# The pooled branch's running sums on GpSimd instead of VectorE, in a two-layer hybrid decoder step

### What is the reference?

```python
def pool_mixer(u, pool_buf, pos0, w_grp, scale):
    ...
    u_ext = jnp.concatenate([pool_buf.astype(u.dtype), u], axis=1)
    uf = u_ext.astype(jnp.float32)
    cs = jnp.pad(jnp.cumsum(uf, axis=1), ((0, 0), (1, 0), (0, 0)))
    pos = pos0 + jnp.arange(T)
    outs = []
    for gi, w in enumerate(POOL_WINDOWS):
        c0, c1 = gi * POOL_GD, (gi + 1) * POOL_GD
        wsum = cs[:, P + 1:P + 1 + T, c0:c1] - cs[:, P + 1 - w:P + 1 - w + T, c0:c1]
        cnt = jnp.minimum(pos + 1, w).astype(jnp.float32)[None, :, None]
        outs.append(wsum / cnt - uf[:, P:, c0:c1])
    pooled = jnp.stack(outs, axis=2).astype(u.dtype)
    y = jnp.einsum('btgc,gcd->btgd', pooled, w_grp).reshape(B, T, D_POOL) * scale
    return y, u_ext[:, u_ext.shape[1] - P:]

def trunk_layer(h, pos0, past, q_block, wbuf, lw, ffn):
    z = h @ lw['w_in'] + lw['b_in']
    glu_in, q, kv_c, kv_s, kv_w, gate, u_pool = jnp.split(z, IN_SPLITS, axis=-1)
    ...
    y_conv, conv_new = conv_module(glu_in, conv_buf, ...)
    y_pool, pool_new = pool_mixer(u_pool, pool_buf, pos0, lw['pool_w'], lw['pool_scale'])
    mix = jnp.concatenate([y_conv, o_att, y_pool], axis=-1) @ lw['w_out'] + lw['b_out']
    h = layer_norm(ALPHA * h + mix, lw['ln1_g'], lw['ln1_b'])
    h = layer_norm(ALPHA * h + ffn(h), lw['ln2_g'], lw['ln2_b'])
```

### Which lines change?

The block of pooled-branch instructions leaves VectorE's stream, where it stood between the last tap with what follows it and the centering, and enters GpSimd's, after the stores of the states. GpSimd starts it when ScalarE has written p1, and signals TensorE by the same semaphore. The fused multiply and subtract of VectorE becomes a tensor_scalar and a tensor_tensor. VectorE goes from its last tap and four small copies straight to the centering.

```diff
--- before.py
+++ after.py
@@ -560,6 +560,10 @@
             done(nc.gpsimd.memset(CBD[:, :], 0.0))
             done(nc.gpsimd.memset(QA[:, NKV * GRP * SEQ:], 0.0), qz_zeroed)
             pool.wait_ge(consts_in, 32)
+
+            def samples(ap):
+                return ap.rearrange("p (b n) -> p b n", b=NB)
+
             for l in range(DEPTH):
 
                 pool.wait_ge(states_in, 16 * 5 * (l + 1))
@@ -572,6 +576,30 @@
                     pool.dma_start(a["out_pool_p"][l, c], ext[:, c, SEQ:EP]).then_inc(out_state, 16)
                     pool.dma_start(a["out_pool_s"][l, c],
                                    ext[:, c, EP:].rearrange("p (b n) -> p b n", b=NB)[:, :, TB:ES]).then_inc(out_state, 16)
+                pool.wait_ge(ln_out, ln_done("lm" if l == 0 else "lm2"))
+                done(nc.gpsimd.memset(ext[:, :, 0:PW - 1], 0.0))
+                done(nc.gpsimd.tensor_copy(win_a[:, :, 0:1], ext[:, :, 0:1]))
+                done(nc.gpsimd.tensor_tensor(win_a[:, :, 1:], ext[:, :, 1:], ext[:, :, 0:EXT - 1], ALU.add))
+                done(nc.gpsimd.tensor_copy(win_b[:, :, 0:2], win_a[:, :, 0:2]))
+                done(nc.gpsimd.tensor_tensor(win_b[:, :, 2:], win_a[:, :, 2:], win_a[:, :, 0:EXT - 2], ALU.add))
+                done(nc.gpsimd.tensor_copy(win_a[:, 1, 0:4], win_b[:, 1, 0:4]))
+                done(nc.gpsimd.tensor_tensor(win_a[:, 1, 4:], win_b[:, 1, 4:], win_b[:, 1, 0:EXT - 4], ALU.add))
+                done(nc.gpsimd.tensor_tensor(win_b[64:P, 1, 8:], win_a[64:P, 1, 8:], win_a[64:P, 1, 0:EXT - 8], ALU.add))
+                done(nc.gpsimd.tensor_copy(win_b[0:64, :, :], win_a[0:64, :, :]))
+                for c in range(2):
+                    inv = CON_[:, CON["invw"] + c:CON["invw"] + c + 1]
+                    done(nc.gpsimd.tensor_scalar(pooled[:, c, 0:SEQ], win_b[:, c, PW - 1:EP], inv, None, ALU.mult))
+                    done(nc.gpsimd.tensor_scalar(samples(pooled[:, c, SEQ:]), samples(win_b[:, c, EP:])[:, :, PW - 1:], inv, None, ALU.mult))
+                done(nc.gpsimd.tensor_tensor(pooled[:, :, 0:SEQ], pooled[:, :, 0:SEQ], ext[:, :, PW - 1:EP], ALU.subtract))
+                for c in range(2):
+                    done(nc.gpsimd.tensor_tensor(samples(pooled[:, c, SEQ:]), samples(pooled[:, c, SEQ:]),
+                                                 samples(ext[:, c, EP:])[:, :, PW - 1:], ALU.subtract))
+
+                first = pooled[:, :, 0:PW]
+                invt = CON_[:, CON["invt"]:CON["invt"] + 2 * PW].rearrange("p (c n) -> p c n", c=2)
+                done(nc.gpsimd.tensor_tensor(first, win_b[:, :, PW - 1:2 * PW - 1], invt, ALU.mult))
+                done(nc.gpsimd.tensor_tensor(first, first, ext[:, :, PW - 1:2 * PW - 1], ALU.subtract), pooled_ready)
+
                 if l == 0:
 
                     pool.wait_ge(z_full, ZI[f"fu1.{NFC - 1}"] + 1)
@@ -1088,31 +1116,6 @@
                     free_z(V.tensor_scalar(cct[HD:P, c, :], ps[:, 0:NBLK, 1], SM[0:HD, 40:41], None, ALU.add))
 
                 blocks(0)
-                dve.wait_ge(ln_out, ln_done("lm" if l == 0 else "lm2"))
-                done(V.memset(ext[:, :, 0:PW - 1], 0.0))
-                dve.wait_ge(states_in, 16 * 5 * (l + 1))
-                dve.wait_ge(z_free["act"], freed(f"p1.{l}"))
-                done(V.tensor_copy(win_a[:, :, 0:1], ext[:, :, 0:1]))
-                done(V.tensor_tensor(win_a[:, :, 1:], ext[:, :, 1:], ext[:, :, 0:EXT - 1], ALU.add))
-                done(V.tensor_copy(win_b[:, :, 0:2], win_a[:, :, 0:2]))
-                done(V.tensor_tensor(win_b[:, :, 2:], win_a[:, :, 2:], win_a[:, :, 0:EXT - 2], ALU.add))
-                done(V.tensor_copy(win_a[:, 1, 0:4], win_b[:, 1, 0:4]))
-                done(V.tensor_tensor(win_a[:, 1, 4:], win_b[:, 1, 4:], win_b[:, 1, 0:EXT - 4], ALU.add))
-                done(V.tensor_tensor(win_b[64:P, 1, 8:], win_a[64:P, 1, 8:], win_a[64:P, 1, 0:EXT - 8], ALU.add))
-                done(V.tensor_copy(win_b[0:64, :, :], win_a[0:64, :, :]))
-                for c in range(2):
-                    inv = CON_[:, CON["invw"] + c:CON["invw"] + c + 1]
-                    done(V.scalar_tensor_tensor(out=pooled[:, c, 0:SEQ], in0=win_b[:, c, PW - 1:EP], scalar=inv,
-                                                     in1=ext[:, c, PW - 1:EP], op0=ALU.mult, op1=ALU.subtract))
-                    done(V.scalar_tensor_tensor(out=samples(pooled[:, c, SEQ:]), in0=samples(win_b[:, c, EP:])[:, :, PW - 1:],
-                                                     scalar=inv, in1=samples(ext[:, c, EP:])[:, :, PW - 1:],
-                                                     op0=ALU.mult, op1=ALU.subtract))
-
-                first = pooled[:, :, 0:PW]
-                invt = CON_[:, CON["invt"]:CON["invt"] + 2 * PW].rearrange("p (c n) -> p c n", c=2)
-                done(V.tensor_tensor(first, win_b[:, :, PW - 1:2 * PW - 1], invt, ALU.mult))
-                done(V.tensor_tensor(first, first, ext[:, :, PW - 1:2 * PW - 1], ALU.subtract), pooled_ready)
-
                 center(f"cm.{l}", conv, 2)
                 scale(f"cvar.{l}", conv, 2, cstd)
                 blocks(1)
```

### What does the profiler show before the change?

The page is one execution under the profiler, slowest core; times in us unless marked ns, Lnnn a source line. Parts: engine busy times, 40 slices in busy tenths (PEclk is TensorE's granted clock), DMA queues, the critical chain, the costliest instruction groups (busy, mean ns, idle before and its releaser), DMA issues.

```text
span 1916.0 us, 28269 instructions
## 1 busy us (share of the span) xinstructions
PE 1731.4 (90%) x10437; PEld 1480.2 (77%) x10437; DVE 1338.9 (70%) x2150; ACT 964.1 (50%) x1295; POOL 51.4 (3%) x74
## 2 busy tenths in 40 slices
PE   4998887979999999979997888869999999999990
PEld 4997455869999999979984457748888888888880
DVE  7796667463434443477977665468888888888886
ACT  4335655242212121223337663148888888888882
POOL 0000000000000000000000000020000000000002
PEclk8999887889999999998999877979999999999995
DMA  3740111112222222215421211258999999999974
GB/s 152 203 137 12 44 67 45 45 44 71 84 89 89 71 85 89 67 44 135 129 88 37 74 34 40 113 206 332 379 379 377 379 379 378 380 376 380 378 318 159
DMA packets 73300, 329.84 MB, mean 172 GB/s; under 512 B 16114, under 2 KB 29106, under 8 KB 55474
## 3 DMA queue, kind: packets, MB, share of 16 engines
q1 hardware_dynamic: 64530, 301.08, 42.7%
q0 software_dynamic: 6800, 23.38, 3.6%
q10 hardware_dynamic: 1872, 4.06, 0.5%
HBM read 309.70 MB, written 22.85 MB: 174 GB/s over the span
## 4 chain that ended last, share of the span: by engine, by line
PE 78%; DVE 15%; ACT 3%; issue 3%; DMA 1%; ACTq 0%; DVEq 0%; POOL 0%; SPq 0%
PE ps L1546 32%; PE ps L1849 19%; PE ps L1870 10%; DVE x L1069 3%; PE ps L1684 2%; PE ps L1582 2%; PE ps L1704 2%; PE ps L1515 1%; PE ps L1654 1%; PE ps L1569 1%; ACT parena L806 1%; DVE parena L1023 1%; DVE w_middle L1016 1%; PE ps L1855 1%; DVE x L1169 1%
## 5 line engine op out<-in xcount | busy, mean ns | idle before, releaser
L795 ACT ACTIVATE w_high<-w 128x1024 fp32r<-128x1024 f32 x82 | 87.0, 1061 | 266.2 <-PE ps L1546 264.9
L1849 PE MATMUL ps<-mixed_high,hidden_low 128*128 128x512 f32 x576 | 188.6, 398 | 2.8 <-DVE hidden_low L1421 2.5
L1849 PE MATMUL ps<-h_high,hidden_low 128*128 128x512 f32 (+1 forms) x576 | 161.1, 358 | 0.0
L1301 DVE TENSOR_TENSOR parena<-parena,ps 128x576 f32<-128x576 f32 x22 | 16.6, 755 | 186.2 <-PE ps L1546 182.3
L1546 PE MATMUL ps<-h_high,w_high 128*128 128x288 f32 x672 | 143.9, 296 | 0.0
L1546 PE MATMUL ps<-h_high,w_low 128*128 128x288 f32 x672 | 143.9, 296 | 0.0
L1546 PE MATMUL ps<-h_low,w_high 128*128 128x288 f32 x672 | 143.9, 296 | 0.0
L911 ACT ACTIVATE mixed_high<-w 128x2048 fp32r<-128x2048 f32 x74 | 139.1, 1913 | 6.7 <-DMA w<-in_moe_gu 4.3
L1546 PE MATMUL ps<-hidden_low,w_high 128*128 128x288 f32 x608 | 131.4, 297 | 0.0
L1849 PEld LDWEIGHTS ps<-mixed_high,hidden_low 128*128 128x128 f32 x576 | 108.4, 188 | 29.0 <-issue 2.6
L1069 DVE SCALAR_TENSOR_TENSOR x<-uext,par,x 128x512 f32<-128x512 f32 x240 | 124.4, 519 | 8.5
(11 more groups left out here) (357 smaller groups left out, 4016.3 us busy)
## 6 DMA issues: line engine op xcount, KB each, us to landing
w<-in_moe_gu SPq DMA_DIRECT2D x61, 2048.0 KB, 8.1
carena<-in_moe_dn SPq DMA_DIRECT2D x48, 1024.0 KB, 7.3
w<-in_split_w SPq DMA_DIRECT2D x82, 512.0 KB, 3.6
w<-in_w_in SPq DMA_DIRECT2D x32, 512.0 KB, 4.2
bias<-in_moe_dn SPq DMA_DIRECT2D x12, 1024.0 KB, 8.9
w<-in_moe_gu_last SPq DMA_DIRECT2D x12, 1024.0 KB, 7.9
parena<-sorted_rows POOLq DMA_DIRECT2D x12, 512.0 KB, 9.4
bias<-in_moe_dn SPq DMA_DIRECT2D x12, 512.0 KB, 10.6
```

The source lines that it names most:

```text
L795: done(nc.scalar.activation(piece_parts[p % 4][0], piece_raw[p % 4], ACT.Copy), w_high)
L1849: last = M(PS[:, 2 + c % 2, 0:n], x_[:, k, :], w[:, k, :], start=(k == j == 0), stop=(k == KD - 1 and j == 2))
```

### How fast was the old version?

| what | value |
|---|---|
| time, median of 3 runs | 1913.72 us (1913.31 to 1913.77) |
| span of the profiled execution | 1916.0 us |
| TensorE matmul busy | 1731.4 us (90%) |
| VectorE busy | 1338.9 us (70%) |
| ScalarE busy | 964.1 us (50%) |
| GpSimd busy | 51.4 us (3%) |
| chain that ended last, by engine | TensorE 78%, VectorE 15%, ScalarE 3%, issue 3% |
| convolution taps (L1069) | 240 instructions, 124.4 us, 519 ns mean |

### Faster or slower?

New time over old: 1.0106, so slower.

With the pooled branch on GpSimd the kernel takes 1932.15 us (median of 4 runs, 1931.49 to 1941.47) against 1913.51 us before (4 runs, 1913.16 to 1913.77): 18.6 us slower. The ratio over all runs is 1.0106, interval 1.0091 to 1.0121; that of the medians, 1.0097, lies inside it. The forecast was 1938 us (1917 to 1953), slower with 81%.

A forecast was written before the change was run, and what follows sets the result against it. TensorE and ScalarE were taken to set the stretch after the convolution. About 17 us of tap stretch, the first 4.4 slack, left 12.6 delaying each of two layers: 25 us over 1914, predicted 1938 us, range 1917 to 1953.

The forecast's parts named there:

- Taking the 9.5 us of pooled-branch work from VectorE returns nothing by itself: After the convolution, the pooled-branch instructions end before ScalarE squares, so the chain of waits doesn't pass through their 9.5 us.
- GpSimd needs 17 to 22 us for it: GpSimd's time for the moved block, some 8,000 columns in some 20 instructions, ending around 980 us in layer 1.
- The taps are stretched by nearly all of GpSimd's active time, 17 us a layer: Both engines exclude each other at SBUF, so VectorE's convolution taps lengthen by about 17 us.
- 4.4 us of slack before TensorE takes the means: Layer 1: VectorE's last tap ends at 977.59 us, TensorE takes the convolution's means at 981.96, absorbing 4.4 us.
- The remaining 12.6 us a layer are the delay: Stretch beyond the slack delays the means, the last projection and all behind: 12.6 us, twice, 25 us.
- The strongest way to the other side is that the engines don't exclude each other, and the time stays: Counter-case at SBUF: GpSimd stays hidden, time stays at 1914 us or 1912; within 0.2% given 15%, faster 4%.

### Why the forecast held, and what was off in it

**Cause.** The change is 18.6 us slower (ratio 1.0106, 1.0091 to 1.0121) because GpSimd's reads of SBUF and the convolution taps on VectorE exclude each other. The taps took 144.8 us instead of 124.4, 10.2 us a layer. With GpSimd's block started behind the last tap and nothing else changed the kernel took 1915.14 us, ratio 1.0004, and the taps 124.4 us again. With memsets over the same columns in place of the block, which read nothing, the time was 1913.72 us and the taps' mean 519 ns, as before the change. By the Trainium skill (SBUF — State Buffer, SBUF: two separate sides) a VectorE instruction in a two-port mode, or one with two SBUF inputs against a GpSimd instruction that reads SBUF, needs a port pair that it shares with GpSimd, and the one that starts first keeps the other out for its whole length. These traces agree on who excludes whom: two-input taps and one-input taps at the double rate were held, one-input taps at the single rate were not (none over 0.689 us). They don't agree on the length: an addition on 1420 columns that takes 2.55 us alone held VectorE for 2.17, and a product with a scalar on 512 columns, 1.57 us alone, for 0.31.

**"Taking the 9.5 us of pooled-branch work from VectorE returns nothing by itself": right.** With the pooled branch left out altogether the kernel took 1916.49 us, ratio 1.0009. The centering came 4 us earlier and then VectorE waited 15.5 us instead of 11.2 for ScalarE.

**"GpSimd needs 17 to 22 us for it": right for an undisturbed run**, 18.9 us; beside the taps it took 23.2, since it waits for taps as they wait for it. It was still far ahead of TensorE's use of the pooled tile.

**"The taps are stretched by nearly all of GpSimd's active time, 17 us a layer": the term that was mis-sized**, 10.2 measured. What held VectorE goes with what GpSimd reads, on average 0.76 ns for each column of each input (0.6 to 0.9 by instruction). The rest of GpSimd's time, its starts and ends, most of its scalar products and its own waits for taps, cost VectorE nothing. An estimate from the 13,500 columns read a layer gives 10.3 us.

**"4.4 us of slack before TensorE takes the means": too large.** The means wait for a PSUM bank that small copies behind the last tap free, not for the tap alone. In the kernel before these end 1.3 us after the tap, at 978.85 us against TensorE's 981.96, so the slack was 3.1 us. The difference between 10.2 and 3.1 us is, within 0.1, the 7.2 us for which TensorE idles in each layer.

**"The remaining 12.6 us a layer are the delay": 9.5 and 10.0 measured.** The forecast had no term for the clock. After 7.2 idle us the granted clock over the means was 0.50 (1.2 GHz), where it was 1.00 (2.4 GHz) before, and means and last projection took 2.3 us more in layer 0 and 2.8 in layer 1. So the stretch was 6.8 us a layer too large, and two errors the other way, 1.3 us of slack and 2.3 to 2.8 of clock, took back more than half of that: the forecast was only 6 us too high, and that it came so near is in part luck. The times (18.6) and the delays of the two stages (19.5) agree within the spread of the runs.

**"The strongest way to the other side is that the engines don't exclude each other, and the time stays": the time was right, the condition another.** They do exclude each other, but once they don't read at the same time the kernel takes 1915.14 us against 1914.02.

**What remains open.** The profiled execution took 3.6 us less between the layers than the one before, at a higher granted clock in attention (0.89 against 0.86), and one of the four runs took 1941.47 us. No run explains how a delay in one stage sets the clock of the next.

### What carries over to other kernels?

Work moved from VectorE to GpSimd isn't parallel to VectorE instructions that read two SBUF tensors, or that read one at the double rate: add up the columns that GpSimd reads, put that time on VectorE's path (here 0.76 ns for each), then ask whether the stage has the slack. Place such work beside waits, beside instructions with one input in PSUM (the centering kept its 1.54 us beside GpSimd's additions) or beside one-input instructions at the single rate instead; here one wait made the loss of 18.6 us vanish. And before moving work, find who ends the stage: here the order of ScalarE's and TensorE's work had a part in it, and squaring and taking the variances earlier gave a ratio of 0.9977, with the branch on GpSimd behind the taps 0.9961.

### What did the runs show of the hardware?

- GpSimd's reads held VectorE for 0.76 to 0.78 ns a column and input in the widest instructions (2.17 us for an addition on 1420 columns, 1.11 us for a copy of 1422) and for 0.6 to 0.9 in the others, memsets on GpSimd for nothing (9.1 us of them a layer, taps at 519 ns as ever).
- The hold goes both ways: the same addition took 2.55 us alone and 2.98 beside the taps.
- A tensor_scalar in fp32 ran at 0.52 ns a column and was held for up to 2.4 us; a tensor_reduce over a length of one ran at 1.05 ns a column and never was.
- On GpSimd alone an addition of 1420 columns took 2.55 us, 1.8 ns a column, against VectorE's 1.64 us; a product with a scalar on 512 columns took 1.57 us, 3.1 ns a column, more per column than the addition. The Trainium skill (GPSIMD Engine Reference, Engine selection) has one-input work at roughly line rate; the copy of 1422 columns in 1.36 us agrees, this product doesn't.
- After 7.2 us without matmuls the granted clock was 0.50, and the next eight matmuls took 4.18 us instead of 2.10.
- A load of ScalarE's function table took 1.28 us.
